# First R^T at full width behind y_hat, k's end-of-chunk scaling behind R's mask, the output norm's root in SBUF

## What was changed

The first level's R^T is formed by one instruction over all 8 tiles for each direction, instead of one for each half: for direction 0 just ahead of R's mask, for direction 1 just behind it. The scalings of k to the chunk's end go from the head's end to behind R's mask (direction 0) and behind level 1 (direction 1). ScalarE writes the norm's root into `scr[0]`, the buffer of the short convolution, so that the first scan step of the next head waits for ScalarE's root and no longer for VectorE's multiply.

```diff
@@ TensorE: merge_r, scan_v
                         q.wait_ge(*m_dve.at((h, d, lv)))
-                        if lv > 1:
-                            q.wait_ge(*rt_act.at((h, d, lv - 1)))
+                        q.wait_ge(*(rt_act.at((h, d, lv - 1)) if lv > 1 else ya_dve.at((h, d, "rt"))))
...
                         q.wait_ge(*s_new.at((h - 1, 7)))
-                        q.wait_ge(*ho_dve.at((h - 1, "n")))
+                        q.wait_ge(*ho_act.at((h - 1, "rs")))
@@ ScalarE: scan, out_rs
-                        q.wait_ge(*ho_dve.at((h - 1, "n")))
+                        q.wait_ge(*ho_dve.at((h - 1, "og")))
...
-                e.activation(out=ps[:], in_=ps[:], func=AF.Exp, scale=-0.5).then_inc(*ho_act.up((h, "rs")))
+                q.wait_ge(*cv_dve.at((min(h + 1, 7), "conv")))
+                e.activation(out=scr[0][:], in_=ps[:], func=AF.Exp, scale=-0.5).then_inc(*ho_act.up((h, "rs")))
@@ VectorE
             def k_decayed(h, d):
+                q.wait_ge(*f_act.at((h, "T")))
+                if h >= 2:
+                    q.wait_ge(*sc_s.at((h - 2, 7)))
                 e.tensor_tensor(out=kd[h % 2][d], in0=ktok, in1=colv(1, d * 8 + h), op=ALU.mult).then_inc(*tk_dve.up((h, d, "kd")))
...
-                for d in range(2):
-                    q.wait_ge(*ya_dve.at((h, d, g, "yh")))
-                    e.tensor_tensor(out=RT[d][:, t, :], in0=Yh[d][:, t, :], in1=over(merge[1 - d][0], 4), op=ALU.mult).then_inc(*ya_dve.up((h, d, g, "rt")))
+
+            def first_rt(h, d):
+                q.wait_ge(*ya_dve.at((h, d, 1, "yh")))
+                e.tensor_tensor(out=RT[d], in0=Yh[d], in1=over(merge[1 - d][0], 8), op=ALU.mult).then_inc(*ya_dve.up((h, d, "rt")))
 
             def merge_m(h, lv):
                 for d in range(2):
+                    if lv == 0 and d == 0:
+                        first_rt(h, 0)
...
-                e.scalar_tensor_tensor(out=oacc[:], in0=oacc[:], scalar=cl[:, 0:1], in1=pst[3][:], op0=ALU.mult, op1=ALU.mult).then_inc(*ho_dve.up((h, "n")))
+                e.scalar_tensor_tensor(out=oacc[:], in0=oacc[:], scalar=cl[:, 0:1], in1=scr[0][:], op0=ALU.mult, op1=ALU.mult).then_inc(*ho_dve.up((h, "n")))
...
                 merge_m(h, 0)
+                first_rt(h, 1)
+                k_decayed(h, 0)
                 for lv in range(1, 7):
                     merge_m(h, lv)
                     if h > 0:
                         scan_v(h - 1, lv + 1)
-                    if lv == 2:
+                    if lv == 1:
+                        k_decayed(h, 1)
+                    elif lv == 2:
                         decays(h)
...
                 w_out(h)
-                for d in range(2):
-                    k_decayed(h, d)
                 if h > 0:
                     out_norm(h - 1)
```

## The computation

```python
def _gated_delta_chunked(q, k, v, g, beta, s0):
    ...
    lower = jnp.where(strict, jnp.einsum('bhncd,bhnsd->bhncs', kb, k) * decay, 0.0)
    tmat = lower + jnp.eye(CHUNK, dtype=jnp.float32)
    rhs = jnp.concatenate([v * beta[..., None], kb * jnp.exp(gc)[..., None]], axis=-1)
    sol = lax.linalg.triangular_solve(tmat, rhs, left_side=True, lower=True, unit_diagonal=True)
    u = sol[..., :dv]
    w = sol[..., dv:]
    ...
    k_dec = k * jnp.exp(gc[..., -1:] - gc)[..., None]

    def step(s, inp):
        u_i, w_i, qd_i, kd_i, a_i, gl_i = inp
        v_new = u_i - jnp.einsum('bhck,bhkv->bhcv', w_i, s)
        o_i = jnp.einsum('bhck,bhkv->bhcv', qd_i, s) + jnp.einsum('bhcs,bhsv->bhcv', a_i, v_new)
        s = s * gl_i[..., None, None] + jnp.einsum('bhck,bhcv->bhkv', kd_i, v_new)
        return s, o_i
    ...
    o = (o * lax.rsqrt(jnp.mean(o * o, axis=-1, keepdims=True) + EPS)
         * p['dn_norm_w'].astype(jnp.float32) * jax.nn.silu(z...))
```

## The kernel as it stood

| what | value |
| --- | --- |
| median of 3 runs | 1205.61 us (1204.68 to 1206.2) |
| the profiled execution | 1204.67 us, span of its slowest core 1203.1 us |
| TensorE busy | 1047.9 us, 87% of the span |
| VectorE busy | 623.0 us, 52% |
| ScalarE busy | 493.7 us, 41% |
| y_hat L1312, half of the tiles (128x512) | 416 ns each |
| first R^T L1315, half of the tiles (128x512) | 417 ns each, x32 |
| k to the chunk's end L1290 (128x1024) | 1216 ns each, x16 |
| root of the norm L1045 on ScalarE | 1008 ns each, x8 |
| the norm's multiply L1368 on VectorE | 1280 ns each, x8 |

### One profiled run, no edit

One profiled execution on the slowest core, in us unless ns is written; L12 is line 12 of the kernel. 1 busy time (PEld: TensorE's weight loads), 2 busy tenths in 40 slices (PEclk: granted clock), 3 DMA queues, 4 the chain that ended last, 5 costly groups with the idle time before them and its releaser, 6 DMA issues.

```text
span 1203.1 us, 21900 instructions; the slowest of 8 cores (1195.4 to 1203.1 us)
## 1 busy us (share of the span) xinstructions
PE 1047.9 (87%) x8001; PEld 547.4 (45%) x8134; DVE 623.0 (52%) x1087; ACT 493.7 (41%) x711; POOL 100.8 (8%) x210
## 2 busy tenths in 40 slices
PE   1399999999899678979888888889789999999996
PEld 0144444444444354646464554646344444444442
DVE  5411211123788476788787878787447531211123
ACT  3421111123898654647575665656310531111121
POOL 2100000000000111112020211111000000000000
PEclk9699999999999779989898989899999999999998
DMA  8998896452430315050524425040847267740002
GB/s 200 163 170 144 129 157 106 73 106 105 71 71 1 47 33 88 17 100 16 97 44 72 63 49 98 18 83 15 147 104 181 52 117 131 136 80 1 1 35 105
DMA packets 31879, 103.06 MB, mean 86 GB/s; under 512 B 5984, under 2 KB 15712, under 8 KB 24224
## 3 DMA queue, kind: packets, MB, share of 16 engines
q0 software_dynamic: 15840, 79.90, 40.1%
q1 hardware_dynamic: 15936, 21.76, 5.3%
HBM read 168.57 MB, written 12.58 MB: 151 GB/s over the span
## 4 chain that ended last, share of the span: by engine, by line
PE 67%; DVE 11%; ACT 9%; issue 8%; DMA 5%; SPq 0%; DVEq 0%; ACTq 0%; POOL 0%; another core or an unknown queue 0%; POOLq 0%
PE ps L404 25%; PE ps L446 13%; PE ps L583 10%; PE ps L759 2%; PE ps L805 2%; PE ps L389 2%; DMA t_ring<-w_ada 2%; PE ps L642 2%; DMA t_xT<-xT 2%; PE ps L650 2%; PE ps L631 1%; DVE t_scr L1243 1%; DMA sb<-t_arena 1%; ACT t_scr L901 1%; ACT t_arena L1005 1%
## 5 line engine op out<-in xcount | busy, mean ns | idle before, releaser
L404 PE MATMUL ps<-t_uT,t_ring 128*128 128x512 bf16 x1379 | 304.7, 381 | 7.8 <-ACT t_uT L863 5.7
L404 PEld LDWEIGHTS ps<-t_uT,t_ring 128*128 128x128 bf16 x1408 | 138.1, 98 | 173.1 <-issue 9.3
L583 PE MATMUL ps<-t_uT,t_ring 128*128 128x512 bf16 x668 | 176.7, 406 | 17.0 <-ACT t_arena L983 6.0
L1164 DVE TENSOR_TENSOR t_arena<-t_scrb,ps 128x1024 bf16<-128x1024 bf16 x38 | 46.4, 1221 | 218.4 <-PE ps L404 218.4
L446 PE MATMUL ps<-t_arena 128*128 128x512 bf16 x691 | 155.5, 379 | 0.9
L876 ACT ACTIVATE t_scrb<-ps 128x1024 bf16<-128x1024 f32 x38 | 38.9, 1023 | 222.6 <-PE ps L404 222.6
L823 ACT ACTIVATE t_scrb<-t_xT 128x512 bf16<-128x512 f32 x64 | 39.3, 627 | 180.5 <-DVE t_xT L1118 156.8
L583 PEld LDWEIGHTS ps<-t_uT,t_ring 128*128 128x128 bf16 x736 | 69.6, 102 | 93.6 <-issue 34.3
L1118 DVE SCALAR_TENSOR_TENSOR t_xT<-ps,t_modx,t_xT 128x512 f32<-128x512 f32 x48 | 36.0, 751 | 137.9 <-PE ps L446 124.7
L446 PEld LDWEIGHTS ps<-t_arena 128*128 128x128 bf16 x704 | 68.8, 98 | 82.5
L480 PE MATMUL ps<-t_uT,t_ring 128*128 128x512 bf16 x371 | 87.9, 384 | 2.0 <-ACT t_uT L836 1.1
(11 more groups left out here) (218 smaller groups left out, 1434.4 us busy)
## 6 DMA issues: line engine op xcount, KB each, us to landing
t_ring<-w_gu POOLq DMA_DIRECT2D x22, 1024.0 KB, 10.1
t_ring<-w_ada POOLq DMA_DIRECT2D x17, 1024.0 KB, 13.5
t_arena<-w_down POOLq DMA_DIRECT2D x16, 704.0 KB, 13.3
t_ring<-w_cxab POOLq DMA_DIRECT2D x8, 1024.0 KB, 17.8
t_ring<-w_qkv POOLq DMA_DIRECT2D x6, 1024.0 KB, 10.5
t_xT<-xT SPq DMA_DIRECT2D x8, 512.0 KB, 16.3
x_s<-t_xT SPq DMA_DIRECT2D x8, 512.0 KB, 2.6
t_ring<-w_zg POOLq DMA_DIRECT2D x8, 512.0 KB, 6.7
```

What stands on the lines that cost most here:

```text
L404: i = e.matmul(ps, lhsT=r[:, o:o + 128], rhs=uT[:, c, half * 512:(half + 1) * 512], start=(c == 0), stop=(c == 7))
L583: m_ = e.matmul(b, lhsT=r[:, part * 1024 + c * 128:part * 1024 + (c + 1) * 128], rhs=uT[:, c, cols], start=(c == 0), stop=(c == 7))
L1164: e.tensor_tensor(out=hT[:, ft, :], in0=scrb[ft % 2][:], in1=gu_pair(2 * ft + 1)[:], op=ALU.mult).then_inc(*hm.up((l, ft)))
```

## On the chip

Run time went down by 0.5%.

The changed kernel took 1199.29 us (median of 4 runs, 1198.43 to 1200.0), the kernel before 1205.57 us: a ratio of 0.995, 95% interval 0.9934 to 0.9966, 6.3 us less. The spans of the slowest cores in the two profiled executions differ by 5.2 us (1203.1 and 1197.9 us).

The account below looks back on a forecast made before the run. TensorE was taken to bound the kernel (87% busy), stopping for VectorE at each head's start. Second scan step 3.0, first head's end 1.3 and tail 1.3 sum to 5.6 us, so 1200.0 us, range 1195.5 to 1204.5.

Parts of the forecast that it names:

- R^T frees about 0.5 us a head: At each head's start, dropping the half-width R^T ahead of the state update removes the second scan step's 0.5 us wait.
- this gain stands by itself: Second scan step's removed wait counted as 3.0 us in six heads; the wait for y_hat shifts with TensorE and stays.
- the root's earlier release is worth nothing in the heads: First scan step released some 1.3 us earlier; little expected to stay, since the wait moves to the step needing v_new.
- 1.3 us in the tail: In the tail a whole projection stands between the scan steps, so the root's 1.3 us earlier release stays as gain.
- 1.3 us net at the first head's end by moving k: First head's end: delay of up to 2.4 us to the next head removed, less the first head's loss; 1.3 us gained.
- k fits into VectorE's idle time behind R's mask from the second head on: Before the first merge's mask VectorE idles 3.20 us; a 1.22 us k multiplication and the 0.7 us R^T fit in.
- The feared 1 us in each of eight heads: Strongest way to slower: R^T and k, 1.9 us, delay the first merge's mask about 1 us net a head; 1208 us; slower 0.07.

## Looking back

### Why the prediction was right in its time and wrong in part of its reasons

The forecast was 1200.0 us, and 1199.29 us was measured. The main cause of the 6.3 us is R^T's leaving the chain ahead of the state update, which is worth something only because TensorE's single wait at the head's start is broken up so that the clock stays high. With R^T moved alone the kernel took 1205.39 us (0.9997 of the kernel before), with the root moved alone 1205.56 us (1.0002); with both it took 1201.0 us (0.9964).

- **R^T frees about 0.5 us a head: right.** The prediction took 0.75 us of VectorE's work out and expected TensorE's 0.5 us wait for the state update to go, and that wait went. Where the clock stays high, a head's start went from 16.2 to 15.6 or 15.7 us.
- **That this gain stands by itself: wrong.** The sum took it as 3.0 us without asking what the rest of the stall does to the clock. With R^T moved alone, TensorE's wait of 1.92 us for the output norm's multiply was followed in three of six heads, mostly every other, by a projection at half clock (1.2 GHz), 3.52 instead of 1.89 us, and the heads' starts took 15.6 and 16.8 us, mostly in turn.
- **That the root's earlier release is worth nothing in the heads: right of the wait, wrong of the time.** The wait did move on, as forecast: 2.0 us became 0.65 us for the root, 0.64 us for a bank and 0.76 us for v_new. And on all eight cores every start of heads 2 to 7 took 15.7 us, at the full clock (2.4 GHz): of these six starts 3.8 us lay at half clock before, 10.2 us with R^T alone and none with the whole change (medians of the cores). That it is the idle time and not the root's place was shown by useless matmuls: with R^T moved and six of them put into the wait, the wait shrank to 0.7 us with the multiply still ahead of the scan, all starts took 15.6 us, and the kernel took 1199.76 us. The Trainium skill ("TensorE: Matmul & The Clock Gate", "HAM oscillation — how this bites in real kernels") tells of a kernel whose TensorE falls to half clock in every pass of its loop, because it waits for DMA between groups of matmuls. This trace agrees that a wait between groups can bring the half clock back in pass after pass, with the 3.52 us; the wait here is for VectorE and, with 1.92 us, shorter than the one told of there, and the measurement decides.
- **1.3 us in the tail: wrong.** The scan's first step there came 1.3 us sooner (6.82 to 5.50 us behind the w products), but with the root moved alone it took 24.9 instead of 22.8 us from there to the fifth step, with TensorE's wait behind the stores of the state 5.6 instead of 4.0 us long. In the whole change too the scan's last step came no sooner (46.6 us behind the w products, 46.0 before).
- **1.3 us net at the first head's end by moving k: mis-sized.** With k moved alone head 1 started its merge 1.23 us sooner, the first head's merges took 0.6 us longer, and the time was 1206.07 us. In the whole change head 1 gained 1.8 us (0.56 of it R^T's) and the first head lost 1.6 us, so that k adds no measurable gain.
- **k fits into VectorE's idle time behind R's mask from the second head on: right in the main.** With k moved alone the starts of heads 3 to 7 kept their 16.2 us, and the merges of heads 2 to 7 grew by 0.6 us in sum. The feared 1 us in each of eight heads did not come; only the first, which has fewer projections, lost as much, and that with R^T moved too (1.6 us).

The count by the traces' medians, from the first head's start to the last head's w: starts of heads 2 to 7 4.0 us less (some 0.5 in each of six heads; the rest, one start on each of five cores that had been at half clock), head 1's start 1.8 less, the first head's merges 1.6 more, the merges of heads 2 to 7 0.4 less, 4.5 us in all (427.1 to 422.6; medians do not add up exactly). The right total thus came from two gains in the sum that did not last and one of the clock that was not in it, so that its closeness is in part luck. The rest up to 6.3 us is not located. Open too is why the clock fell behind only half of equally long waits, and in the kernel before behind one on each of five cores at most. The length of a wait alone does not decide it: behind the wait for y_hat, 1.5 to 1.9 us long, the projection ran mostly at half clock in heads 1 to 7 of every core in every kernel measured, 3.57 instead of 1.89 us. The change left this loss, some 1.7 us a head by these two numbers, where it was.

### What to carry to other kernels

When a shorter chain moves the time by nothing, compare the granted clock stretch by stretch before a new wait is looked for: a saved half microsecond a head was hidden by a projection at half clock. A wait of the busiest engine that can't be removed may still be worth breaking up or filling; here the wait for y_hat is the next one to try, which no run did. Parts of a change that bring nothing one by one are to be tried in pairs before they are dropped.

### What was not expected of the hardware

Six useless matmuls of 512 columns a head, 36 in all, took 5.6 us off the kernel with R^T moved alone (1205.39 to 1199.76 us; 0.9997 to 0.9953 of the kernel before). And the low clock kept a rhythm: with R^T moved alone long and short starts alternated (16.7, 15.6, 16.8, 15.6 us on one core), with R^T and k moved together strictly on seven of the eight cores, and in that way it ate the gain almost whole. With the tail's scan released 1.3 us sooner, TensorE's wait behind the state's stores was 1.6 us longer (4.0 to 5.6 us), though no part of the change touched the stores; that the one made the other is not shown.
